# Four PSUM banks for the linear-attention projections, whole side products inside its cores, five members behind the embedding norm

**Profiler page.** How to read it: one execution, slowest core, us unless ns; L and a number is a source line. 1 busy time by engine, 2 the same in 40 slices (tenths; PEclk the granted TensorE clock), 3 DMA queues, 4 the chain that set the end, 5 groups by cost and what they waited for, 6 DMA issues and landing times.

```text
span 3844.6 us, 52996 instructions
## 1 busy us (share of the span) xinstructions
PE 3710.0 (97%) x21300; PEld 3010.2 (78%) x21300; DVE 1803.8 (47%) x2338; ACT 868.3 (23%) x1360; POOL 2247.6 (58%) x2188
## 2 busy tenths in 40 slices
PE   5999999999999999999999999999989999999998
PEld 4787678887787678888888677888778876778886
DVE  5644653244744753124543654523455436553335
ACT  3332110004232110003421532000243225320002
POOL 3413768776513777774646356777645553567774
PEclk9999999999999999998999999999989999999998
DMA  4223444342223443332224132333312331323332
GB/s 186 89 84 108 140 149 145 117 148 77 75 87 106 140 148 107 98 97 66 83 75 123 53 99 83 98 96 97 98 52 84 99 95 53 110 83 98 97 96 72
DMA packets 191907, 385.55 MB, mean 100 GB/s; under 512 B 21424, under 2 KB 21552, under 8 KB 190000
## 3 DMA queue, kind: packets, MB, share of 16 engines
q1 hardware_dynamic: 169488, 337.72, 29.2%
q10 hardware_dynamic: 22176, 44.45, 3.3%
HBM read 361.11 MB, written 20.97 MB: 99 GB/s over the span
## 4 chain that ended last, share of the span: by engine, by line
PE 85%; DVE 10%; ACT 3%; DMA 1%; issue 1%; ACTq 0%; SPq 0%; DVEq 0%
PE psum L428 18%; PE psum L430 18%; PE psum L429 18%; PE psum L493 3%; PE psum L495 2%; PE psum L494 2%; PE psum L515 2%; PE psum L452 2%; PE psum L453 2%; PE psum L460 2%; PE psum L985 1%; PE psum L960 1%; PE psum L612 1%; PE psum L600 1%; PE psum L619 1%; PE psum L817 1%
## 5 line engine op out<-in xcount | busy, mean ns | idle before, releaser
L2274 POOL TENSOR_TENSOR w_lo<-raw,w_hi 128x512 fp32r<-128x512 f32 x1080 | 1483.0, 1373 | 327.0 <-ACT w_hi L1125 239.0
L2271 POOL TENSOR_SCALAR w_hi<-raw 128x512 fp32r<-128x512 f32 x1054 | 729.0, 692 | 1218.4 <-DMA raw<-weight_chunks 1214.3
L428 PE MATMUL psum<-in_hi,w_hi 128*128 128x512 f32 x1920 | 761.6, 397 | 1.2 <-DVE ma L2145 0.9
L429 PE MATMUL psum<-in_lo,w_hi 128*128 128x512 f32 x1920 | 749.1, 390 | 0.0
L430 PE MATMUL psum<-in_hi,w_lo 128*128 128x512 f32 x1920 | 748.6, 390 | 0.0
L428 PEld LDWEIGHTS psum<-in_hi,w_hi 128*128 128x128 f32 x1920 | 361.8, 188 | 89.1 <-issue 12.6
L429 PEld LDWEIGHTS psum<-in_lo,w_hi 128*128 128x128 f32 x1920 | 361.8, 188 | 80.0 <-issue 6.2
L430 PEld LDWEIGHTS psum<-in_hi,w_lo 128*128 128x128 f32 x1920 | 361.5, 188 | 75.6
L493 PE MATMUL psum<-in_hi,w_hi 128*128 128x512 f32 x576 | 252.6, 438 | 0.0
L495 PE MATMUL psum<-in_hi,w_lo 128*128 128x512 f32 x576 | 225.5, 392 | 0.0
L494 PE MATMUL psum<-in_lo,w_hi 128*128 128x512 f32 x576 | 225.5, 392 | 0.0
(11 more groups left out here) (422 smaller groups left out, 6752.3 us busy)
## 6 DMA issues: line engine op xcount, KB each, us to landing
raw<-weight_chunks SPq DMA_DIRECT2D x1080, 256.0 KB, 2.6
ada_col<-ada_slabs SPq DMA_DIRECT2D x80, 512.0 KB, 4.1
spill<-gate_st ACTq DMA_DIRECT2D x58, 256.0 KB, 2.7
ada_at<-ada_slabs SPq DMA_DIRECT2D x8, 1024.0 KB, 15.8
gin<-spill ACTq DMA_DIRECT2D x32, 256.0 KB, 3.3
mgs<-spill ACTq DMA_DIRECT2D x32, 256.0 KB, 2.8
sml<-small ACTq DMA_DIRECT2D x4, 1024.0 KB, 5.1
spill<-nt ACTq DMA_DIRECT2D x14, 256.0 KB, 2.6
```

What stands on the lines that cost most here:

```text
L428: pe.matmul(bank[:], wh, hi[:, i, :], start=(i == 0), stop=False)
L429: pe.matmul(bank[:], wh, lo[:, i, :], start=False, stop=False)
L2271: ins = ts(w_hi[:, slot, :], raw[:, slot, :], 1.0, 1.0, ALU.mult, ALU.mult)
L2274: ins = tt(w_lo[:, slot, :], raw[:, slot, :], w_hi[:, slot, :].bitcast(F32), ALU.subtract)
```

**Starting point.**

| | before |
|---|---|
| time, median of 3 runs | 3844.73 us (3839.51 to 3846.04) |
| the profiled execution | 3846.49 us, span 3844.6 us |
| TensorE (PE) matmuls busy | 3710.0 us, 97% |
| VectorE (DVE) busy | 1803.8 us, 47% |
| ScalarE (ACT) busy | 868.3 us, 23% |
| GpSimd (POOL) busy | 2247.6 us, 58% |

**Computes.**

```python
def hybrid_layer(h, p_i, ...):
    u = rms_norm_2(h, g_mix_pre)
    (gq, gk, gv, gg, ra_f, ra_b, aq, ak, av, gate_a, gate_b) = jnp.split(u @ w_in, offsets, axis=-1)
    la_f = jax.nn.log_sigmoid(ra_f @ w_alpha_up[0] + b_alpha[0]) / GLA_TAU    # la_b likewise
    o_f = gla_chunked(qh, kh, vh, la_f)                                      # 4 heads, both directions
    o_b = gla_chunked(qh[:, ::-1], kh[:, ::-1], vh[:, ::-1], la_b[:, ::-1])[:, ::-1]
    branch_a = (rms_norm_2(o_f + o_b, g_gla_out) * jax.nn.silu(gg)) @ w_o_gla
    ...                                                                      # attention: branch_b
    mixed = jax.nn.sigmoid(gate_a) * branch_a + jax.nn.sigmoid(gate_b) * branch_b
    h = h + rms_norm_2(mixed @ w_out, g_mix_post)
    gate, up = jnp.split(rms_norm_2(h, g_ffn_pre) @ w_ffn_in, 2, axis=-1)
    h = h + rms_norm_2((jax.nn.silu(gate) * up) @ w_ffn_out, g_ffn_post)
    e = p_i @ w_ple_proj
    h = h + rms_norm_2(jax.nn.sigmoid(h @ w_ple_gate) * e, g_ple_post)
    return h
```

**Change tried.** The projections inside linear attention rotate over banks 0 to 3 from the start (before: three banks for heads 0 and 1, two for heads 2 and 3). The side product gets no piece ahead of cores 0 to 2 (before four each) and 16 ahead of core 3 (before 14); with the six and two pieces inside each core, eight pieces, one whole side product, fall into each of cores 0 to 2. What is left is done behind core 3, where `fill` now does 24 pieces and did 14. The decay of head 3 stands ahead of the value products of head 2 instead of behind them, on TensorE and on ScalarE. Behind the norm of the embedding gate five members are stepped, two of them in banks of the helper pool, instead of three.

```diff
-FILL_CORE = (4, 4, 4, 14)
+FILL_CORE = (0, 0, 0, 16)
...
-        BANKS = {"lin": (0, 1, 2), "bg": (3,), "aux": (4, 5, 6, 7), "lin2": (0, 1), "bg2": (2, 3)}
+        BANKS = {"lin": (0, 1, 2), "bg": (3,), "aux": (4, 5, 6, 7), "lin2": (0, 1), "bg2": (2, 3),
+                 "lin4": (0, 1, 2, 3)}
...
-            def group(members, key):
-
-                stepped(members, key, ("lin", "lin", "bg"), "lin")
+            def group(members, key, pools=("lin", "lin", "bg")):
+
+                stepped(members, key, pools, "lin")
...
+                lane[0] = "lin4"
                 gla_in(l, 0, h_in, 0, 1)
                 gla_decay(l, 2)
                 gla_in(l, 1, h_in)
-                lane[0] = "lin2"
                 for h in range(GH):
                     gla_core(l, h)
                     if h + 2 < GH:
-                        gla_in(l, h + 2, h_in, second=None if h else 3)
+                        gla_in(l, h + 2, h_in, first=None if h else 3)
                 fill(DT * (DT + 1))
...
-                group([(("pg", l, m), "w_ple_gate", l, m) for m in range(3)], ("pl", l))
-                for m in range(3, DT):
+                group([(("pg", l, m), "w_ple_gate", l, m) for m in range(5)], ("pl", l), ("lin", "lin", "bg", "aux", "aux"))
+                for m in range(5, DT):
...
-                        gla_in(l, h + 2, second=None if h else 3)      # ScalarE
+                        gla_in(l, h + 2, first=None if h else 3)
```

More of the change, by code:

```diff
@@ L283, in emit @@
         jobs = {}
-        used = {pool: 0 for pool in ("lin", "bg", "aux", "lin2", "bg2")}
+        used = {pool: 0 for pool in ("lin", "bg", "aux", "lin2", "bg2", "lin4")}
         ranks = {"lin": 0, "bg": 0, "aux": 0, "late": 0}
-        BANKS = {"lin": (0, 1, 2), "bg": (3,), "aux": (4, 5, 6, 7), "lin2": (0, 1), "bg2": (2, 3)}
+        BANKS = {"lin": (0, 1, 2), "bg": (3,), "aux": (4, 5, 6, 7), "lin2": (0, 1), "bg2": (2, 3),
+                 "lin4": (0, 1, 2, 3)}
         uses_of = {}
```

**After the run.** Run time stayed within half a per cent, down by 0.43%.

The changed kernel takes 3830.36 us (median of 11 runs, 3824.13 to 3837.35); the kernel before took 3845.97 us in the runs beside it (11 runs, 3839.51 to 3854.5). The ratio is 0.9957, 95% interval 0.9946 to 0.9967: faster by 0.43%, about 16 us (the medians differ by 15.6 us). The profiled execution has a span of 3829.2 us.

What follows compares the result with a forecast made beforehand. TensorE, busy 97% of the span, was taken as the bound. Closing its waits, 6 + 5 + 1 - 1.5 = 10.5 us off 3844.7, gave about 3834 us, range 3826 to 3843.

Steps and rivals of the forecast that it cites:

- 6 us for the first stage: Gate embedding, both layers: five members outlast VectorE's making of low parts, so nearly all 6 us of TensorE's waits go.
- 4.5 us net for the second: Linear attention: 5 us from the value products plus 1 us from core 3, less 1.5 us for new waits.
- the time is a sum of TensorE's waits: Whole kernel: matmuls are neither added nor removed, so the change only closes or opens gaps of TensorE, busy 97%.
- the 6.0 us of waits behind the embedding norm go: Gate embedding: TensorE's 8 waits for VectorE's low parts, 6.0 us over both layers, nearly all vanish with five members.
- VectorE delivers a tile every 2.4 us: Gate embedding: 2.07 us of work plus 6.0/16 us of wait per tile; five members make 3.45 us, more than that.
- a fourth bank frees the value products: Linear attention: the value products' two waits of 2.5 us for ScalarE to empty a bank vanish, 5.0 us.
- core 3 waited 1.0 us for the factors, and two more pieces cover it: Linear attention, core 3: one 1.0 us wait for the factors is covered by two more pieces ahead, 1.4 us.
- the pieces ahead of cores 0 to 2 covered nothing: Linear attention: dropping four pieces, 2.7 us, ahead of each is free, since VectorE idled up to 24.5 us and factors were early.
- The feared way to a slower kernel: Cores 0 to 2: late factors make six cores wait 2.7 us each, 16.4 against 12 gained, about 3849 us; slower 0.06.
- the wait for the states stays at 4.9 us: Inside the linear attention cores: TensorE's 4.9 us wait stays, as what stands between scores and states is unchanged.
- 1 to 2 us of new waits come: Linear attention: a side product closes just ahead of the norm sum, its bank may be wanted at once; 1 to 2 us charged.

**Why the prediction was right in its direction and 5 us short.**

The main cause: TensorE is busy for 97% of the span, and the change closes its gaps in two stages without adding or removing a matmul. Behind the embedding norm, two members more give TensorE enough work per feature tile to outlast VectorE. With only the five members changed, this stage (from its first matmul to the root of the next norm) went from 106.8 to 96.7 us over both layers, and the kernel from 3847.45 to 3837.85 us. In linear attention a fourth bank and an earlier decay of head 3 take away waits (the bank alone made the stage 6.6 us shorter; leaving the decay in its old place made it 7.8 us longer than with the whole part). With only the attention part changed, this stage (from the first decay product to the first output product) went from 462.0 to 450.4 us over both layers, and the kernel from 3847.45 to 3835.97 us. The whole change measured 0.9957 of the time before (0.9946 to 0.9967); 3834 us were forecast, 3826 to 3843 as the range, and 3830.36 us came out. The forecast had 6 us for the first stage and 4.5 us net for the second; the stages fell by 10.2 and 11.6 us.

- **That the time is a sum of TensorE's waits: right.** TensorE's summed busy time was 3710.0 us before and 3710.6 after; the rest of the span fell from 134.6 to 118.6 us.
- **That the 6.0 us of waits behind the embedding norm go: right; that they are worth 6 us: too low.** The stage fell by 10.2 us. The mis-sized term is the gap. The profile counts idle time from the end of the matmul ahead, 0.39 us behind its start, while matmuls in a stream start 0.23 us apart. Before the change, a low product listed with a wait of 0.69 us started at 2744.26, 1.07 us behind the matmul ahead of it at 2743.19: 0.84 us were lost. The three low products behind the gap then took 0.81 us instead of 0.69, for the next matmul started at 2745.07.

```profile
2743.19 0.39 PE L453 MATMUL psum<-in_hi,w_lo 128*128 128x512 f32 x1
...
2745.07 0.39 PE L452 MATMUL psum<-in_hi,w_hi 128*128 128x512 f32 x1
```

That is 0.27 us lost beyond the 0.69 listed; by an estimate from this one, eight such gaps make about 2 us. Another 1.5 us lie in the tail of layer 0: the sums of the next norm and its root took 4.5 us where they took 6.0 (5.6 to 6.0 in the five programs with three members, 4.5 in the two with five). Why the tail got shorter stays open. The Trainium skill's page "TensorE: Matmul & The Clock Gate", section "Step-by-step: what each phase is for", says that the end of one matmul overlaps the start of the next and that an isolated one cannot hide its own end. The trace agrees as far as the ends that the profile models can show it: a matmul is shown 0.39 us long where the next one starts after 0.23 us.
- **That VectorE delivers a tile every 2.4 us: wrong, though the conclusion held.** That rate came from spreading 6.0 us of waits over all sixteen tiles, while in each layer the first tiles were early and four of eight waited. Before the change, the subtractions that make the low part start at 2743.52, 2745.79, 2748.99, 2752.42 and 2755.62: 3.0 us apart on average. Five members take 3.40 us a tile in the trace (2741.58 to 2744.98), so they still outlast it, by 0.4 us and not by 1. By an estimate from the same rows, four members (12 x 0.23 = 2.76 us) fall 0.2 us a tile short of it; four were not run. What makes VectorE slow is in its rows: the subtraction took 0.69 us at 2743.52 and 1.66 us at 2745.79, while GpSimd's weight split ran from 2745.30 for 1.60 us.

```profile
2743.52 0.69 DVE L2124 TENSOR_TENSOR in_lo<-x,in_hi 128x512 fp32r<-128x512 f32 x1
...
2745.79 1.66 DVE L2124 TENSOR_TENSOR in_lo<-x,in_hi 128x512 fp32r<-128x512 f32 x1
```

```profile
2745.30 1.60 POOL L2274 TENSOR_TENSOR w_lo<-raw,w_hi 128x512 fp32r<-128x512 f32 x1
```

The Trainium skill's page "SBUF — State Buffer", section "SBUF: two separate sides", says that VectorE, when it reads two operands from SBUF, and a GpSimd instruction that reads SBUF share a port pair under an exclusive lock held for a whole instruction. The trace agrees: a subtraction that takes its 0.69 us once the split is done would end at 2745.30 + 1.60 + 0.69 = 2747.59, and it ended at 2747.45.
- **That a fourth bank frees the value products: right; that it is worth 5.0 us: too low.** With only the fourth bank added, for heads 0 and 1, the value products of head 1 took 11.51 us in each layer where they took 14.27 and 15.38, the attention stage was 6.6 us shorter, and the kernel took 3838.58 us against 3847.45.
- **That core 3 waited 1.0 us for the factors, and two more pieces cover it: the cause was misread, and the cure is not shown.** The row names `ot`, VectorE's reading of an output bank. Before the change, in layer 1, the last factor was ready at 3025.40 us, and the scores started at 3036.87, when VectorE had read that bank (3036.07 + 0.75 us):

```profile
3024.71 0.69 DVE L2002 TENSOR_TENSOR kd<-gk,ln 128x512 f32<-128x512 f32 x1
...
3036.07 0.75 DVE L2058 SCALAR_TENSOR_TENSOR ot<-psum,col,rsg 128x512 f32<-128x512 f32 x1
```

```profile
3036.87 2.05 PE L862 MATMUL psum<-qd,kd 128*128 128x128 f32 x16 [1.02 <-DVE ot L2058]
```

The wait is gone with the change. But with only the five members changed, which keeps the old pieces, it does not show either.
- **That the pieces ahead of cores 0 to 2 covered nothing, because VectorE idled up to 24.5 us for the scores: wrong as argued.** With the pieces moved alone, TensorE waited 2.7 us for the scores in core 1 of each layer, the stage grew by 3.8 us and the time did not change (ratio 0.9997). Before the change VectorE had no idle time for the scores of core 1; it came to them straight from the decay of head 3, at 1920.85 us. The long idle time was another core's. The forecast passed over the moved decay, and that is what saved it, which was luck: with everything of the attention part but the decay's place, the same waits came to 5.4 us and the stage to 458.2 us; with the decay ahead of the value products it is 450.4 us. The feared way to a slower kernel, a wait of 2.7 us at each of six cores, came true at two of those six, one in each layer, and only without the earlier decay.
- **That the wait for the states stays at 4.9 us: wrong.** It fell to 2.3 us. Of the 4.9 us, 1.37 and 1.34 us stood in core 1 of the two layers, and they came from the same late decay: before the change VectorE finished the decay of head 3 at 1920.81 us and read the scores of core 1 at 1920.85, so its states were late too. With only the attention part changed, decay ahead, core 1 waits for the states in neither layer. The forecast looked only at what stands between scores and states, which is unchanged, and not at when VectorE gets to the scores.
- **That 1 to 2 us of new waits come: not shown.** The waits for the gate's bank and for `ma` grew by 0.7 and 0.9 us in the profile of the whole change. With only the attention part changed, which closes its side products in the same places, they came to 0.7 and 0.9 us, as in the kernel before.

The stages add up to 21.8 us in the profiles, the two parts measured alone to 8.1 + 11.5 = 19.6 us, and the whole change to 16 us with an interval of about 13 to 21. In the profiles, 6.4 us of the 21.8 do not show in the spans (3844.6 to 3829.2 us): 3.1 us were lost in the first block and 3.3 us between the stages, all in code that the change does not touch. Seven executions of that code spread by 12.3 and 5.0 us, so chance is enough to explain it. Whether something of the sum is lost in every execution stays open: the interval holds the 19.6 us and ends just short of the 21.8.

**What to carry to other kernels.**

Where one engine is busy nearly all the time, add up its waits by stage and give each gap more than the list shows: here a listed wait of 0.69 us cost about 0.96. Filler work ahead of a stage may hide a chain of other engines that no wait shows; before taking it out, follow the chain, and move the chain's start forward in the same step, as the decay was here (without it the stage grew from 450.4 to 458.2 us). A rotation over more banks needs every other user of these banks to close its sums before the rotation returns; by the order of the code, whole side products and four banks therefore go together for the last two heads.

**What was not expected of the hardware.**

Identical code, the first block of seven programs, took 1791.2 to 1803.5 us in single profiled executions, a spread of 12 us, three quarters of the change itself. From 900 to 1070 us the granted clock lay between 0.91 and 0.98 of full speed; the lowest is shown above, the highest is that of the kernel with the pieces moved alone:

```profile
900.00:1070.00 170.00, 165.55 (x1304) 131.26 (x1304) 108.35 (x125) 68.90 (x105) 84.94 (x72) 0.98 0.25 76
```

It entered that stretch of code 5.6 us ahead of the changed kernel and left it 13.9 us ahead. Stage lengths inside one trace spread less between kernels with the same stage: 450.4 and 450.4, 96.6 and 96.7, 462.0 and 460.5, and 105.8 to 108.0 us over five kernels. That made them the better measure for parts of a few us.

ScalarE's part of the decay of one head is long for its six activations: in the kernel with the pieces moved alone it ran from 1894.66 to 1901.47 us, 6.8 us, of which two table loads took 1.28 us each. TensorE waited for this chain, by way of VectorE, though ScalarE is busy for only 23% of the span.
